# Compressing the sample cache behind the projection, in one block with the attention inputs and the prompt compression

### What is the reference?

```python
h = _rmsnorm(x, g[0])
proj = h @ w_in                              # 1024 -> 2560 columns (q and six k/v groups) and 48 gates
q, k_c, k_s, k_w = rotary(...)               # the rest of proj are values and gates
past = cache_nsa_kv[a][page_table]           # sample: 4 pages of each of 8 sequences
full = concatenate([past, new_rows], 1)      # prompt: new_rows alone

def _compress(x, pe, w, n_blk):              # of k_c and of v_c
    c = x[:, :(n_blk + 1) * 16].reshape(b, n_blk + 1, 16, heads, 64)
    first = einsum('bcjgd,jde->bcge', c + pe[:16, None, :], w[:16])
    second = einsum('bcjgd,jde->bcge', c + pe[16:, None, :], w[16:])
    return first[:, :n_blk] + second[:, 1:]
```

### What was edited?

The front keeps only x, its norm and its transposes, in buffers that belong to the projection's result; it casts the first weight blocks right behind each tile and then issues the load of the taps. The pages are loaded in four quarters (half of the sequences, keys or values, 16 transfers of 128 KB each): two at the head of the projection's queue, ahead of its weight blocks 8 to 19, the third after the last weight block has been cast, the fourth in the next stage. One stage, `middle`, replaces `attention_inputs` and the prompt's `compress` and takes in the sample compression and the bias: its 32 steps carry one piece of the other work each, and the prompt's 16 steps run beside steps 15 to 31. The taps are loaded once instead of twice, and all pages are loaded by SyncE.

```diff
 def token_major(core, seg, dest, roped=None, ahead=None, behind=None):
             def _(sp):
                 late_loads(core, sp)
+                if ahead:
+                    ahead(sp)
                 load_stage(core, sp, seg, first)
+                if behind:
+                    behind(sp)
...
+    def load_quarter(self, eng, n):
+        h, kv = n // 2, n % 2
+        for b in range(4 * h, 4 * h + 4):
+            for m in range(NPAGE):
+                page = eng.value_load(self.page_ids[0:1, b * NPAGE + m:b * NPAGE + m + 1], ...)
+                r = (b % 2) * NPAGE + m
+                eng.dma_start(self.quarters[n][b // 2 % 2][r:P:2 * NPAGE, :, :],
+                              cache[bass.ds(page, 1)]...[:, :, kv * KVW:(kv + 1) * KVW]
+                              ).then_inc(self.landed[n], 16)
+    def load_early(self, sp):
+        sp.wait_ge(self.ids_in, 16)
+        self.load_quarter(sp, 0)
+        self.load_quarter(sp, 1)
+    def load_third(self, sp):
+        n_blocks = self.core.stream[0][0]
+        sp.wait_ge(self.core.w_hi, n_blocks)
+        sp.wait_ge(self.core.w_lo, n_blocks)
+        self.load_quarter(sp, 2)
...
 def front(core, at, cache):                      # queue: ident, x, gain, blocks 0-3, consts, page ids, blocks 4-7
                 for i in range(NT):
                     act.wait_ge(h_turned, i + 1)
                     act.copy(cols(core.hhi, i), banks(i, 1)).then_inc(h_hi, 1)
+                    if i < 4:
+                        cast_hi(core, act, 0, -1, i, 0)
-                compress_scalar(core, c, act, between)
...
-                taps.load(pool)
                 for l in range(2):
                     pool.dma_start(rows[0:3, l, :], io["ffn_conv_w"][l]).then_inc(rows_in, 16)
...
                 for k in range(4):
                     cast_lo(core, pool, 0, -1, k, 0)
+                cache.taps.load(pool)
...
+def middle_sync(core, m, sp):
+    sp.dma_start(cache.gw, ...)
+    sp.dma_start(io["out_nsa_p"][0, 0]..., m.at.qkv[:, 0:4, 1024:2048]).then_inc(core.prompt_rows_out, 16)
+    cache.load_quarter(sp, 3)
+    sp.wait_ge(core.prompt_rows_out, 16)
+    sp.wait_ge(m.sample.turned, 8)
+    for kv in range(2):
+        sp.dma_start(cache.spare[kv * 64:kv * 64 + 64, :, :], io["out_nsa_p"][0, 0]...).then_inc(m.chunks_in, 16)
+    write_rows(core, m.at, sp)
...
+def middle_tensor(core, m, pe):                  # piece(q): bias, queries, gates, keys, gate rows, prompt steps
+    pe.wait_ge(cache.taps.landed, 128)
+    compress_turn(core, m.sample, pe, 0)
+    compress_turn(core, m.sample, pe, 1)
+    for q in range(m.sample.steps):
+        compress_turn(core, m.sample, pe, q + 2)
+        compress_sum(core, m.sample, pe, q)
+        piece(q)
...
-                front(core, cmp, Taps(core, own, "sample"))
-            token_major(core, 0, at.qkv, roped=(0, 1, 2, 3, 4, 6, 8))
-                    attention_inputs(core, at, kk, write_and_read)
-                    compress(core, cmp, taps, ...)
+                    front(core, at, cache)
+                    token_major(core, 0, at.qkv, (0, 1, 2, 3, 4, 6, 8), cache.load_early, cache.load_third)
+                    middle(core, at, cmp, cache, kk)
                 attention(core, at, cmp, kk)
```

More of the change, by code:

```diff
@@ L528, in both, with __init__ @@
         return self.weight[:, kv, a, :, :].rearrange("p h e -> p (h e)")
+class Cache:
+    def __init__(self, core, kk, ctx):
+        self.core = core
+        self.taps = Taps(core, ctx)
+        self.page_ids = core.sb("chunk_pages", [1, DB * NPAGE], I32, ctx)
+        self.pe_rows = core.sb("pe_rows", [64, DH], F32, ctx)
+        self.spare = core.sb("chunks_spare", [P, 8, KVW], F32, ctx)
+        self.second = core.sb("chunks_second", [P, 2, 8, KVW], F32, ctx)
+        rows = lambda x, n: x[:, 0:n * KVW].rearrange("p (a c) -> p a c", c=KVW)
+        flat = lambda w: w[:, :, :].rearrange("p k c -> p (k c)")
+        wst, whi, wlo = flat(core.wst), flat(core.whi), flat(core.wlo)
+        keys = kk[:, :, :, :].rearrange("p y g t -> p (y g t)").bitcast(F32)
+        third = wst[:, 0:16 * KVW].rearrange("p (w a c) -> p w a c", w=2, c=KVW)
+        self.quarters = [
+            (rows(keys, 8), self.spare[:, :, :]),
+            (self.second[:, 0], self.second[:, 1]),
+            (third[:, 0], third[:, 1]),
+            (rows(wlo.bitcast(F32), 8), rows(whi.bitcast(F32), 8))]
+        self.pairs = wst[:, 16 * KVW:16 * KVW + DEEP * 512].rearrange("p (q c) -> p q c", q=DEEP)
+        at = 8 * KVW
+        small = wlo.bitcast(F32)
+        self.prompt_pairs = small[:, at:at + DEEP * 128].rearrange("p (q c) -> p q c", q=DEEP)
+        self.prompt_second = small[0:DH, at + DEEP * 128:at + DEEP * 128 + 256].rearrange("p (s c) -> p s c", s=2)
+        self.gw = whi.bitcast(F32)[:, at:at + KD * 48].rearrange("p (k c) -> p k c", c=48)
+        self.gwhi = whi[:, 2 * at + 2 * KD * 48:2 * at + 3 * KD * 48].rearrange("p (k c) -> p k c", c=48)
+        self.gwlo = whi[:, 2 * at + 3 * KD * 48:2 * at + 4 * KD * 48].bitcast(BF16).rearrange(
+            "p (k c) -> p k c", c=48)
+        self.landed = [core.lasting(f"quarter_in{n}") for n in range(4)]
+        self.ids_in = core.lasting("page_ids_in")
+    def load_quarter(self, eng, n):
+        cache = self.core.io["cache_nsa_kv"][0]
+        h, kv = n // 2, n % 2
+        for b in range(4 * h, 4 * h + 4):
+            for m in range(NPAGE):
+                page = eng.value_load(self.page_ids[0:1, b * NPAGE + m:b * NPAGE + m + 1], min_val=0,
+                                      max_val=self.core.io["cache_nsa_kv"].shape[1] - 1)
+                r = (b % 2) * NPAGE + m
+                eng.dma_start(self.quarters[n][b // 2 % 2][r:P:2 * NPAGE, :, :],
+                              cache[bass.ds(page, 1)].rearrange("o (p a) s g d -> (o p) a (s g d)", a=8)[
+                                  :, :, kv * KVW:(kv + 1) * KVW]).then_inc(self.landed[n], 16)
+    def load_early(self, sp):
[7 more added lines that the diff above has]
+        self.load_quarter(sp, 2)
@@ L550, in compress_tensor @@
[L550 to L581, removed]
@@ new lines, in __init__, with compress_turn @@
+            core.sig(f"{name}_{n}") for n in (
+                "taps_turned", "taps_moved_act", "taps_moved_dve", "chunks_summed", "second_shifted",
+                "blocks_combined", "cmp_cleared"))
+def compress_turn(core, c, pe, q):
+    if q >= c.steps:
+        return
+    n = c.parts
+    tile, p0, landed, _, _ = c.units[q // 16]
+    kv, j = q // 8 % 2, q % 8
+    if j == 0:
+        for signal, value in landed(kv):
+            pe.wait_ge(signal, value)
+    pe.wait_ge(c.moved_act, since(2 * (q - c.deep + 1)))
+    pe.wait_ge(c.moved_dve, since(2 * (q - c.deep + 1)))
+    for w in range(c.tiles):
+        for u in range(2):
+            last = pe.transpose(c.turn_at(q)[:, (2 * w + u) * n:(2 * w + u + 1) * n],
+                                tile(kv, w)[:, j, u * P:(u + 1) * P],
+                                core.ident[p0(kv):p0(kv) + n, p0(kv):p0(kv) + n])
+    last.then_inc(c.turned, 1)
@@ L584, in compress_move, with compress_sum @@
+def compress_sum(core, c, pe, q):
+    kv, j, s = q // 8 % 2, q % 8, q // 8
+    if j == 0:
+        pe.wait_ge(c.combined, since(c.adds * (s + 1 - c.sums)))
+    pe.wait_ge(c.moved_act, 2 * q + 2)
+    pe.wait_ge(c.moved_dve, 2 * q + 2)
+    moving = c.pairs[:, q % DEEP, :].rearrange("p (w e r) -> p e w r", w=c.tiles, e=4 * c.c)
+    pe.matmul(c.sum_at(s)[:, 0:4 * c.n], c.taps.both(kv, j), moving, start=(j == 0), stop=(j == 7)
+              ).then_inc(c.summed, 1)
 def compress_move(core, c, eng, copy, q, par, moved):
@@ L591, in compress_move @@
             "p (wu a c r) -> p wu a c r", a=2, c=c.c, r=r)[:, :, par]
-        src = core.ps[par * DH:(par + 1) * DH, q % DEEP, 0:2 * c.tiles * c.parts].rearrange(
+        src = c.turn_at(q)[par * DH:(par + 1) * DH, 0:2 * c.tiles * c.parts].rearrange(
             "p (wu c h r) -> p wu c h r", c=c.c, h=2, r=r)[:, :, :, h]
         copy(dst, src).then_inc(moved, 1)
[L597 to L609, removed]
@@ L612, in compress_vector @@
[L612 to L633, removed]
@@ new lines, in compress_shift, with compress_scalar, compress_combine @@
+def compress_shift(core, c, act, s):
+    act.wait_ge(c.summed, 8 * s + 8)
+    act.wait_ge(c.combined, since(c.adds * (s - 1)))
+    act.copy(c.second[:, s % 2, :], c.sum_at(s)[DH:P, 0:4 * c.n]).then_inc(c.shifted, 1)
+def compress_scalar(core, c, act, q):
+    compress_move(core, c, act, act.copy, q, 0, c.moved_act)
+    if q % 8 == 1 and q > 8:
+        compress_shift(core, c, act, q // 8 - 1)
+def compress_combine(core, c, dve, s):
+    n, (_, _, _, b0, nb) = c.n, c.units[s // 2]
+    dest = (c.cmp.vcT if s % 2 else c.cmp.kcT)[:, b0:b0 + nb, :]
+    dve.wait_ge(c.shifted, s + 1)
+    for g in range(KVH):
+        one, two = c.sum_at(s)[0:DH, g * n:(g + 1) * n], c.second[:, s % 2, g * n:(g + 1) * n]
+        out = dest[:, :, g * 32:g * 32 + 32]
```

(282 more changed lines are left out.)

187 lines of the change are left out of this document (38 added, 149 removed).

### What did one profiled run look like?

How to read it: one execution, slowest core, us unless ns; L and a number is a source line. 1 busy time by engine, 2 the same in 40 slices (tenths; PEclk the granted TensorE clock), 3 DMA queues, 4 the chain that set the end, 5 groups by cost and what they waited for, 6 DMA issues and landing times. The chain is left out here.

```text
span 1750.5 us, 33723 instructions
## 1 busy us (share of the span) xinstructions
PE 1584.0 (90%) x13100; PEld 1274.7 (73%) x13100; DVE 782.7 (45%) x1341; ACT 621.7 (36%) x1111; POOL 599.0 (34%) x458
## 2 busy tenths in 40 slices
PE   5989967988879889999999988999967999999997
PEld 4668855656657667888888876877755788888886
DVE  2643145455555346644442244354355554443323
ACT  4433222323323344333332144435435433333222
POOL 3023200101110325655553325323142665555330
PEclk9999976989989898999999998999989999999999
DMA  9623046211112421333343222333221133334311
GB/s 214 158 73 95 27 130 236 76 49 49 48 48 73 121 61 37 109 96 95 96 128 100 77 59 60 118 102 118 94 66 56 58 99 96 96 100 118 98 39 52
DMA packets 227444, 158.62 MB, mean 91 GB/s; under 512 B 12810, under 2 KB 221354, under 8 KB 227010
## 3 DMA queue, kind: packets, MB, share of 16 engines
q1 hardware_dynamic: 225484, 151.48, 29.4%
q0 software_dynamic: 1856, 5.70, 1.5%
HBM read 146.46 MB, written 19.02 MB: 95 GB/s over the span
## 5 line engine op out<-in xcount | busy, mean ns | idle before, releaser
L282 POOL TENSOR_TENSOR wlo<-wst,whi 128x1024 bf16<-128x1024 f32 (+1 forms) x180 | 417.3, 2322 | 517.9 <-ACT whi L271 517.9
L298 PE MATMUL ps<-hhi,whi 128*128 128x272 f16 x1760 | 493.0, 280 | 21.4 <-PEq L184 21.4
L299 PE MATMUL ps<-hlo,whi 128*128 128x272 bf16 x1760 | 493.0, 280 | 0.0
L300 PE MATMUL ps<-hhi,wlo 128*128 128x272 f16 x1760 | 493.0, 280 | 0.0
L271 ACT CAST whi<-wst 128x1024 f16<-128x1024 f32 (+1 forms) x180 | 197.3, 1103 | 190.0 <-PE ps L300 179.4
L298 PEld LDWEIGHTS ps<-hhi,whi 128*128 128x128 f16 x1760 | 172.8, 98 | 56.0 <-issue 22.7
L299 PEld LDWEIGHTS ps<-hlo,whi 128*128 128x128 f16 x1760 | 172.7, 98 | 34.3
L298 PE MATMUL ps<-g_hi,whi 128*128 128x272 f16 x704 | 196.5, 279 | 0.0
L299 PE MATMUL ps<-g_lo,whi 128*128 128x272 bf16 x704 | 196.5, 279 | 0.0
L300 PE MATMUL ps<-g_hi,wlo 128*128 128x272 f16 x704 | 196.5, 279 | 0.0
L300 PEld LDWEIGHTS ps<-hhi,wlo 128*128 128x128 bf16 x1760 | 172.8, 98 | 32.5
(11 more groups left out here) (410 smaller groups left out, 2604.5 us busy)
## 6 DMA issues: line engine op xcount, KB each, us to landing
wst<-in_ffn_w_up SPq DMA_DIRECT2D x88, 512.0 KB, 3.7
wst<-in_ffn_w_down SPq DMA_DIRECT2D x32, 704.0 KB, 4.7
wst<-in_gla_w_in SPq DMA_DIRECT2D x24, 512.0 KB, 3.7
wst<-in_nsa_w_in SPq DMA_DIRECT2D x20, 512.0 KB, 3.5
out_win_s<-in_state_win_kv SPq DMA_DIRECT2D x8, 1016.0 KB, 17.0
chunks<-in_cache_nsa_kv SPq DMA_DIRECT2D x16, 256.0 KB, 25.9
chunks<-in_cache_nsa_kv POOLq DMA_DIRECT2D x16, 256.0 KB, 21.5
wst<-in_cache_nsa_kv SPq DMA_DIRECT2D x32, 128.0 KB, 2.2
```

Of the source, the lines that this page charges most:

```text
L282: pool.tensor_tensor(core.wlo[:, k, 0:w], core.wst[:, k, 0:w], core.whi[:, k, 0:w], ALU.subtract).then_inc(core.w_lo, 1)
L298: pe.matmul(out, a_hi, b_hi, start=start and j == 0, stop=False)
L299: pe.matmul(out, a_hi, b_lo, start=False, stop=False)
L300: last = pe.matmul(out, a_lo, b_hi, start=False, stop=stop and j == n - 1)
```

### What were the times without the change?

| | |
|---|---|
| median of 3 runs | 1755.96 us (1754.8 to 1757.53) |
| span of the profiled execution | 1750.5 us |
| PE busy | 1584.0 us (90%) |
| DVE, ACT, POOL busy | 782.7, 621.7, 599.0 us |
| DMA | 158.62 MB, mean 91 GB/s |

### What was expected?

A chain leads up to the projection; TensorE paces projection and sample compression. Projection 58 us earlier, middle block at 173 us, attention at about 256 us (19 us earlier), plus perhaps 3 us from clock: 23 us less, 1733 us, range 1716 to 1750.

### Faster or slower?

New time over old: 1.0108, so slower.

| | before | after |
|---|---|---|
| median | 1756.70 us (4 runs) | 1775.41 us (1772.72 to 1776.25, 4 runs) |
| ratio, 95% interval | | 1.0108 [1.0094, 1.0123] |
| profiled execution: time, span | span 1750.5 us | 1776.25 us, span 1774.4 us |
| PE, DVE, ACT, POOL busy | 1584.0, 782.7, 621.7, 599.0 us | 1588.8, 791.0, 621.3, 593.7 us |
| DMA | 158.62 MB | 157.58 MB |

What follows compares the result with a forecast made beforehand.

Steps and rivals of the forecast that it cites:

- the block's time: Middle block: sample steps about 50 us, bias 7, TensorE's gates, keys and queries 11, prompt 8 instead of 18; 76 us.
- The page issues in the projection: Projection queue: 32 page loads first, about 1 us each; ninth weight block issued some 40 us in, 3 us of stall allowed.
- The front's end: End of the front: the projection starts at about 50 us, 58 us earlier than before.
- The last x rows: Front: with compression, bias product and competing page and tap traffic gone, they come about 8 us earlier.
- The chain behind them: Front: the norm chain after the x rows keeps its 20 us; casts and tap issue behind it add about 10 us.
- The gain at attention's start: Start of attention: running at full clock instead of half gives perhaps 3 us more.
- The strongest way to slower: Projection and middle block: page issues delay weight blocks 15 us or more, half clock adds 30 us; about 1775 us; slower: 0.09.

### Why was the prediction wrong?

The forecast was 23 us faster, 1733 us, with 1716 to 1750 as the range; the kernel became 18.7 us slower, 1775.4 us. It put attention's first matmul at 256 us, and it came at 299.1 us. The 43 us between lie, in order of time, in the front (5.5 us), in the projection (6.0), in the way into the merged block (3.3), in the block itself (26.5) and in the way from it to attention (1.8).

**The main cause, and the step that failed: the block's time was taken as a sum of TensorE's shares.** The block of sample compression, attention inputs and prompt compression was forecast at 76 us: 50 us for the sample steps, 7 for the bias, 11 for gates, keys and queries, 8 for the prompt. It took 102.5 us. Nearly the same work had taken 104.5 us in separate places before (44.4 to 107.7 us, barrier included, and 228.0 to 269.2 us). The sum took for granted that small pieces put between the steps fill gaps. But ScalarE and VectorE each ran the piece of a step ahead of the next step's moves, so the eight steps that carry a key became a closed loop over three engines, of 3.93 us a round, where a plain sample step takes 1.29 us. With the keys' cast and rest done one step later, and nothing else changed, these steps went from 37.0 to 20.8 us, the block to 86.8 us and the kernel to 1757.9 us. That alone gives back 17.5 of the 18.7 us lost. Two smaller losses, worth 8.7 and 13.1 us when each was taken away alone, follow below; together the three are more than the net loss, since the change also gained.

**The rest of the block's error, 10.8 us, was not tested.** It lies in the first six steps, with bias, queries and gates: by the forecast's shares the last 18 steps, with the prompt's work, should take 36 us (18 of the 32 steps of 50 us, and 8 us), and they took 35.4. The first six take 30.2 us at a granted clock of 0.60, mostly the lower of TensorE's two levels, 1.2 GHz, where the forecast took durations of steps at a granted clock of 1.00. TensorE is busy for 27.2 of the 30.2 us, so this points to the clock more than to waits: with three changes made together (the keys one step later, four weight blocks between the page loads, the taps issued before the casts) these steps ran at 0.71 and took 27.7 us. What held the clock down there stays open.

**The page issues in the projection: mechanism right, size too small.** It was forecast that the 32 page loads delay the ninth weight block to about its first use, for 3 us of stall. They took 42 us to issue, 1.3 us each, and the block was issued at 43 us into the stage, close to the 40 us forecast; but loading, ScalarE's cast and GpSimd's two casts of the pair come behind. TensorE waited 5.75 us and then started again at the lower clock (0.51 from 110 to 113 us). With four weight blocks issued between the first two quarters of the pages the kernel took 1766.8 us, 8.7 us less. The Trainium skill, in "Trainium Kernel Development and Optimization", section Key Constraints, says that DMAs from several queues share the same 16 DMA engines and that several issuers save only the sequencer's issue time. This case fits that: before, two engines issued the pages, and on one queue the issue time was the price; no run here gave half of the issues back to a second engine.

**The front's end: 55.5 us instead of 50.** The forecast's terms (24.5 - 8 + 20 + 10) make 46.5 us; the 3.5 us up to 50 have no name in it. Three terms were off by about 3 us each. The last x rows came 5 us earlier, not 8. The chain behind them did not keep its length: VectorE's scaling of a tile took 1.28 us before and up to 3.13 us now, beside GpSimd's casts. And from the front's last transpose to the projection 13.1 us passed instead of 10: with the taps issued before the casts the projection started at 45.0 us, 10.5 us earlier, where the issue itself takes 6 us, and the kernel took 1762.3 us at the median.

**The way into the block: 3.3 us that were not in the sum.** The third page quarter is still being issued at 185.5 us while TensorE is done at 183.3 us, and the next stage's first matmul starts 5.2 us after the start of the projection's last one, instead of 1.9 us. That the one causes the other is likely but not shown: with the three changes together, which leave that quarter's place alone, the 5.2 us are still there.

**The way out of the block.** The forecast's 173 us and 76 us make 249 us, and the 7 us up to 256 have no name in it. Between the block's last product and attention 8.8 us pass; before the change 6.4 us passed there.

**The gain at attention's start did not come.** Three microseconds were hoped for from a full clock; the granted clock in its first 20 us is 0.62 for 0.64 before, and attention to the end takes 1475.3 us for 1475.0.

**The strongest way to slower** had been named with its time, 1775 us, and a chance of 0.09. That the number was met is in part luck. It wanted weight blocks held back by 15 us or more and a block stretched by 30 us through a falling clock. The stall was 5.75 us and the projection 9 us longer; the block was stretched by 26.5 us, of which 15.7 came from the order of instructions; and the front and the ways in and out of the block, which that sum left out, added the rest. The doubt was in the text, but the chance was far too low for a sum that rested on untried interleaving in engines that work in program order.

With the three changes together the kernel takes 1740.4 us, 0.9917 [0.9899, 0.9936] of the one before. So the new order as a whole, with the single load of the taps and the early casts that came with it, is worth something; the way it was first interleaved cost more. How much each of its parts is worth was not separated.

### What carries over to other kernels?

Filling TensorE's gaps with small work of another kind paid here only once the helper engines took each piece behind the next step's own work, not ahead of it (20.8 us for 37.0 in the eight steps); write down the cycle of one step across all in-order engines before summing one engine's shares. Loads that were moved to a quieter place still cost their issue time on that queue (here 42 us for 32): count it against the first load behind them, and against the casts that follow that load. And look at what each engine does last in a stage: moving GpSimd's 6 us of issue ahead brought the next stage 10.5 us forward.

### What did the runs show of the hardware that was not expected?

- The front, which ends with GpSimd's DMA issues, ended late. The last issue ended at 49.5 us and landed 4.7 us after its start, at 53.6 us; the next stage's first instruction came at 55.1 us. With those issues moved ahead, the next stage began 1.1 us behind VectorE's last instruction. Whether the barrier waits for the landing or for something else of that queue was not separated.
- VectorE's scaling of a 128x1024 tile by a row of gains, both operands in SBUF, took 1.28 us alone and up to 3.1 us beside GpSimd's casts, whose operands are in SBUF too. In the front before, where no cast ran then, and then in the front after (minimum, median, maximum in ns):

```profile
L828 DVE SCALAR_TENSOR_TENSOR htok<-wlo,root,gain_rows x2: 1276/1276/1276, 36.4 to 38.7; 128x1024 f32<-128x1024 f32 x2
```

```profile
L826 DVE SCALAR_TENSOR_TENSOR qkv<-qkv,root x3: 1284/3048/3126, 24.4 to 38.3; 128x1024 f32<-128x1024 f32 x2, 32x1024 f32<-32x1024 f32 x1
```

  The Trainium skill's "GPSIMD Engine Reference", section 1 (Specifications), says that GpSimd shares its SBUF interfaces with VectorE, and that VectorE's instructions with two SBUF inputs contend. The trace agrees, and shows that one waits for the other:

```profile
30.94 5.19 POOL L282 TENSOR_TENSOR wlo<-wst,whi 128x1024 bf16<-128x1024 f32 x2 [26.44 <-ACT whi L271]
...
34.06 1.21 DVE L809 TENSOR_TENSOR hlo<-ps,hhi 128x1024 bf16<-128x1024 f32 x1
35.19 2.02 DVE L826 SCALAR_TENSOR_TENSOR chunks_second<-qkv,root 128x1024 f32<-128x1024 f32 x1
...
38.12 2.12 POOL L282 TENSOR_TENSOR wlo<-wst,whi 128x1024 bf16<-128x1024 f32 x1 [1.99 <-ACT whi L271]
38.27 3.05 DVE L826 SCALAR_TENSOR_TENSOR qkv<-qkv,root 32x1024 f32<-32x1024 f32 x1
```

  The scalings that start at 35.19 and 38.27 us both end 1.1 us after the cast beside them (37.21 after 36.13, 41.32 after 40.24). The subtraction at 34.06 us, with one operand in PSUM, takes 1.21 us beside a cast, as without one. No run took the casts away.
- A 128 KB page load whose address comes from a register cost SyncE 1.3 us from one to the next (32 of them in 42 us), of which the DMA instruction is 0.54 us.
